# Query transposes set inside the query product of cross attention, and the recurrence's keys taken from logarithms

## The chip, the cores and the metric

The kernel runs on one core of a Trainium2 chip. The metric is the device time of one execution in microseconds (us). TensorE (PE) multiplies and transposes, VectorE (DVE), ScalarE (ACT) and GpSimd (POOL) work element by element, SyncE (SP) issues weight loads. PEld is TensorE's weight load, shown on a row of its own.

## The reference

Two layers of an encoder trunk on 512 tokens of width 1024, in float32. Each layer has a token mixer (a gated linear recurrence with 4 heads beside a sparse attention), a cross attention into 256 memory tokens, and a mixture of 16 experts. Two parts matter here. The recurrence, per head:

```python
log_f = jnp.logaddexp(jnp.log(lb), jnp.log1p(-lb) + jax.nn.log_sigmoid(z))
k = (1.0 - lb) * jax.nn.sigmoid(-z)
b = jnp.cumsum(lfb, axis=2)
diff = b[:, :, :, None, :] - b[:, :, None, :, :]
decay = jnp.exp(jnp.where(causal, diff, -jnp.inf))
scores = jnp.einsum('bhtk,bhsk,bhtsk->bhts', qb, kb, decay)
o_intra = jnp.einsum('bhts,bhsv->bhtv', scores, vb)
new_state = exp(b_last) * state + einsum('bhsk,bhsv->bhkv', kb * exp(b_last - b), vb)
```

And the cross attention, with 4 heads of 128:

```python
q = rms_norm((h @ w_q).reshape(bsz, seq, X_HEADS, X_DH), qn_gain)
logits = jnp.einsum('bshd,bmhd->bhsm', q, k) * (X_DH ** -0.5)
p = jax.nn.softmax(logits, axis=-1)
o = jnp.einsum('bhsm,bmhd->bshd', p, v).reshape(bsz, seq, X_WIDTH)
return o @ w_o
```

## The kernel before

Tokens go in T = 4 tiles of 128; the width of 1024 is K = 8 steps of 128. Every engine runs its own written order, and semaphores tie them. TensorE's results go through 8 banks in turn, in the one order of `products()`; a product may open its bank when the product 8 places earlier has been emptied, by the engine that `ON_VECTOR` names, and `EMPTIED` holds each engine's order of emptying. A float32 `matmul` call shows as two records in the trace, a `transpose` call as one.

**Recurrence.** For each of 4 heads, the 512 tokens on the free axis, TensorE runs 7 levels (`HALVES` = 64, 32, ..., 1) and one diagonal product. Level n multiplies keys (`KLS`) by queries (`QLS`), 8 records (L778). Ahead of each level stand 2 calls, 4 records, of a projection of the next head (`side_steps`, L759). After level 6 come 4 transposes of `XX` ("kdT", L622), the diagonal product, the state products "dS" (L790) and the output products (L799 from `SCT`, L804 from the state `ST`), and then the next head. Who makes the operands:
- ScalarE makes from a gate product the `E1` = exp(-z), `L1` = ln(1 + E1), `L2` = ln(1 + lb E1) and `S1` = exp(-L1) (L1213 to L1218, the function `forget`).
- VectorE subtracts L1 from L2 (L1751), sums it along the tokens into `BB` in 4 scans (L1757), and makes the keys `KK` = E1 (1 - lb) S1 (L1794) and queries `QQ` (L1797).
- For level n VectorE writes BB minus its value at the middle of each block (L1770). ScalarE takes the exponential of both halves with opposite signs (L1253, L1254). VectorE multiplies the second half by QQ (L1778), GpSimd the first half by KK (L1454). VectorE copies the level's scores under a mask (L1787).
- At a head's end VectorE writes BB minus its last value (L1822), ScalarE makes three exponentials (L1267 to L1269), GpSimd makes `XX` = KK times the third (L1460), and TensorE transposes it. VectorE's scans for the next head wait for these exponentials (semaphore "ends"), and behind them stand L1787 for the diagonal product, L1832, and the state steps (L1836, L1839), which TensorE awaits.

**Cross attention.** TensorE's order is: query product of tile 0, the last token transposes, query product 1, transposes of queries 0, logits of tile 0, query product 2, transposes of queries 1; then for each tile the transposes of the probabilities, the next tile's logits (L880), the values (`attend_x`), and query product 3 or the output projection, with the remaining query transposes behind them. A query product is 8 calls, 16 records. All these matmuls but the logits have the helper's line L615, all transposes L622. After a query product ScalarE copies it to `TOK` (L1116), takes four squares with sums (L1094) and two small steps (L1098, L1100); VectorE then scales it (L1918, `queries_x`), TensorE transposes it, ScalarE copies the transposes to `QT` (L1116), and the logits may start. VectorE takes the peaks of the logits (`peak_x`, L1922, L1924), ScalarE the exponentials (L1320), VectorE normalises (L1929, L1932).

Of the kernel before, what the change touches and what calls it, by code (L numbers as in the profile page):

```python
# [8 lines left out]
ALU = mybir.AluOpType  # L9
# [4 lines left out]
P = 128  # L14
# [3 lines left out]
HEADS, DH = 4, 128  # L18
# [125 lines left out]
def cross_products():  # L144
# [58 lines left out]
ON_VECTOR = ("hT", "hxT", "hfT", "q", "lv", "dS", "lg", "pv", "xa", "xo", "pxT", "xx", "rt", "rank")  # L203
# [10 lines left out]
for h in range(1, HEADS):  # L214
    EMPTIED["dve"].remove(("q", h))
    EMPTIED["dve"].insert(EMPTIED["dve"].index(("dS", h - 1)) + 1, ("q", h))

# [23 lines left out]
    "forget", "queries",  # L241
# [75 lines left out]
def hybrid_block(nc, x, mem, positions, w_in, b_wqb, b_wqidx, w_out, x_wq, x_wk, x_wv, x_wo,  # L317
                 w_re, w_gu, w_dn, colparams, rowparams, lb_raw, freqs, ident, masks, zeros, out):
    ctx = ExitStack()
    with ctx:  # L320
# [72 lines left out]
        one_lb = sb("one_lb", [HEADS])  # L393
# [10 lines left out]
        E1, L1, L2, S1 = (XC[:, 512 * n:512 * n + 512] for n in range(4))  # L404
# [10 lines left out]
        BB, KK, QQ, SCT, KDT, XX = (AB[:, 512 * n:512 * n + 512] for n in range(6))  # L415
# [33 lines left out]
        rn_o = take_small(T * HEADS).rearrange("p (t n) -> p t n", t=T)  # L449
        widx = take_small(T * IDX_HEADS).rearrange("p (t n) -> p t n", t=T)  # L450
# [131 lines left out]
        def _(pe):  # L582
# [5 lines left out]
            with pe.Fori(0, DEPTH) as L:  # L588
# [176 lines left out]
                for h in range(HEADS):  # L765
                    for n in range(LEVELS + 1):
# [152 lines left out]
                qx_transposes(0)  # L919
# [3 lines left out]
                qx_transposes(1)  # L923
                for t in range(T):
# [9 lines left out]
                    if t == 0:  # L934
                        queries_x(3)
                        used()
                        qx_transposes(2)
# [123 lines left out]
        def _(act):  # L1061
# [22 lines left out]
            with act.Fori(0, DEPTH) as L:  # L1084
# [122 lines left out]
                act.wait_ge(sem["lb_ready"], 1)  # L1207

                def forget(h):
# [938 lines left out]
```

## Time and profile before

| | |
|---|---|
| median of 3 runs | 1534.87 us (1533.2 to 1535.02) |
| the profiled execution | 1534.87 us, its span 1533.3 us |
| TensorE busy | 1360.1 us, 89% of the span |
| VectorE busy | 705.4 us, 46% |
| ScalarE busy | 477.6 us, 31% |
| GpSimd busy | 147.6 us, 10% |
| cross attention's query part | 442.6 to 488.4 us, and 1190.2 to 1235.9 us |
| recurrence | 236 to 346 us, and 985 to 1094 us |

A timeline merges neighbouring instructions of one line into one row. The record of a matmul reaches past the start of the next by the length of the pipeline, so the time that a group takes of TensorE is the distance from its start to the start of the next group, where nothing waits. A bracket at the end of a row is the idle time before it and the instruction that ended it.

### The profile page before, as it was taken

What the parts mean: (1) busy time and instruction counts of PE and PEld (TensorE: products, weight loads), DVE (VectorE), ACT (ScalarE), POOL (GpSimd) and SP (SyncE); (2) the same over time, 40 slices, a digit from 0 to 9 for tenths busy, and PEclk for the clock granted to TensorE, in tenths of its full rate; (3) what the DMA queues carried; (4) which work ended last, traced back from release to release, by engine and by line L of the source; (5) the groups of instructions that cost most, each with busy time, mean ns of one, the idle gap of its engine ahead of it and who ended that gap; (6) DMA issues with size and microseconds to landing.
All of it is one profiled execution on the core that took longest, in us unless ns stands there. A gap on an engine that the chain in (4) does not pass through costs nothing. (4 is left out here: it accounts for less than half of the span.)

```text
span 1533.3 us, 15275 instructions
## 1 busy us (share of the span) xinstructions
PE 1360.1 (89%) x4737; PEld 737.8 (48%) x4738; DVE 705.4 (46%) x1597; ACT 477.6 (31%) x1281; POOL 147.6 (10%) x191
## 2 busy tenths in 40 slices
PE   5999998998998929999799999998899894799992
PEld 2544545665545614444355444455564453344441
DVE  3263798976423321111134539989672244112112
ACT  4434714544223301111143345345431322011110
POOL 1100002220000020100020000122100001100002
PEclk9999999999999959999999999999999897799997
DMA  9771310004112156999762130100402024499975
GB/s 310 294 295 55 110 55 1 1 1 165 55 55 110 56 192 227 353 383 356 267 235 71 55 110 0 55 1 1 165 1 99 11 110 159 169 346 345 345 279 192
DMA packets 92920, 233.56 MB, mean 152 GB/s; under 512 B 8433, under 2 KB 11057, under 8 KB 92849
## 3 DMA queue, kind: packets, MB, share of 16 engines
q1 hardware_dynamic: 70688, 159.18, 28.7%
q0 software_dynamic: 18304, 67.15, 11.3%
q10 hardware_dynamic: 3856, 6.35, 1.3%
q8 instruction: 36, 0.59, 0.2%
q14 instruction: 36, 0.29, 0.1%
HBM read 188.62 MB, written 44.04 MB: 152 GB/s over the span
## 5 line engine op out<-in xcount | busy, mean ns | idle before, releaser
L615 PE MATMUL bank<-ring,HT 128*128 128x512 f32 (+1 forms) x1184 | 510.1, 585 | 11.2 <-DVE QT L2085 4.0
L615 PEld LDWEIGHTS bank<-ring,HT 128*128 128x128 f32 x1184 | 223.5, 193 | 261.5 <-issue 242.9
L2076 DVE TENSOR_TENSOR QT<-KT,bank 128x256 f32<-128x256 f32 x32 | 13.5, 421 | 236.9 <-ACT KT L1380 236.9
L615 PE MATMUL bank<-ring,XC 128*128 128x512 f32 x256 | 119.5, 607 | 0.9 <-issue 0.9
L615 PE MATMUL bank<-AR,QT 128*128 128x512 f32 x256 | 115.6, 594 | 1.6 <-DVE QT L2085 1.0
L1380 ACT ACTIVATE KT<-bank 128x256 f32<-128x256 f32 x32 | 12.3, 385 | 261.5 <-PE bank L615 261.5
L759 PE MATMUL bank<-HT,ring 128*128 128x512 f32 x192 | 91.4, 599 | 0.0
L994 PE MATMUL bank<-idn,XC 128*128 128x128 f32 x256 | 35.0, 282 | 46.3 <-DMA XC<-expert_tokens 46.3
L1388 ACT ACTIVATE HT<-bank 128x512 f32<-128x512 f32 x64 | 38.2, 597 | 105.6 <-PE bank L615 105.6
L615 PEld LDWEIGHTS bank<-AR,QT 128*128 128x128 f32 x256 | 46.1, 190 | 49.6 <-issue 48.1
L615 PEld LDWEIGHTS bank<-ring,XC 128*128 128x128 f32 x256 | 46.8, 195 | 45.3 <-issue 45.3
L994 PEld LDWEIGHTS bank<-idn,XC 128*128 128x128 f32 x256 | 31.2, 146 | 62.5 <-DMA XC<-expert_tokens 46.7
L1906 DVE TENSOR_TENSOR X<-X,bank 128x512 f32<-128x512 f32 x32 | 22.0, 687 | 85.4 <-PE bank L615 85.4
L1787 DVE COPY_PREDICATED AR<-mask,bank 128x512 f32<-128x512 uint8 x64 | 46.6, 728 | 26.5 <-PE bank L778 26.4
L1115 ACT ACTIVATE AR<-bank 128x512 f32<-128x512 f32 x44 | 26.2, 596 | 103.9 <-PE bank L615 73.3
L2070 DVE TENSOR_TENSOR HT<-bank,cols 128x512 f32<-128x512 f32 x64 | 41.2, 682 | 34.5 <-PE bank L994 34.5
L615 PE MATMUL bank<-ring,KT 128*128 128x512 f32 x128 | 56.4, 593 | 0.0
L1611 DVE TENSOR_TENSOR HT<-bank,cols 128x512 f32<-128x512 f32 x48 | 30.7, 684 | 53.7 <-PE bank L622 53.7
L1470 POOL DMA_INDIRECT expert_tokens<-XC,slots x16 | 15.6, 976 | 405.5 <-DVEq L2034 401.3
L1677 DVE SCALAR_TENSOR_TENSOR TOK<-TOK,small,rows 128x128 f32<-128x128 f32 x64 | 18.2, 347 | 77.9 <-ACT small L1100 77.9
L1726 DVE MATCH_REPLACE8 SC<-small,SC 128x256 f32<-128x256 f32 (+2 forms) x96 | 51.2, 540 | 0.0
L1197 ACT ACTIVATE AR<-bank 128x256 f32<-128x256 f32 (+2 forms) x96 | 44.5, 496 | 18.9 <-PE bank L726 15.9
(276 smaller groups left out, 1980.0 us busy)
## 6 DMA issues: line engine op xcount, KB each, us to landing
ring<-in_w_gu SPq DMA_DIRECT2D x32, 2048.0 KB, 12.4
AR<-in_w_dn SPq DMA_DIRECT2D x32, 1024.0 KB, 14.7
ring<-in_w_in SPq DMA_DIRECT2D x12, 2048.0 KB, 9.2
XC<-expert_tokens POOLq DMA_DIRECT2D x32, 512.0 KB, 7.5
expert_outputs<-HT POOLq DMA_DIRECT2D x32, 512.0 KB, 6.5
expert_tokens<-SC POOLq DMA_DIRECT2D x6, 2048.0 KB, 23.1
ring<-in_w_out SPq DMA_DIRECT2D x4, 2048.0 KB, 7.9
ring<-in_x_wk SPq DMA_DIRECT2D x2, 2048.0 KB, 10.7
```

What stands on the lines that cost most here:

```text
L615: last = nc.tensor.matmul(bank, a, b, start=n == 0, stop=n == len(pairs) - 1)
L759: nc.tensor.matmul(banks[n % BANKS], a, b, start=k == 0, stop=k == K - 1)
L994: last = nc.tensor.transpose(bank[:, k * P:(k + 1) * P], XB[:, q % TURN, (4 * n + k) * P:(4 * n + k + 1) * P], idn)
L1115: ins = nc.scalar.activation(dst, bank, ACT.Copy) if scale is None else \
L1197: em.empty(nc.scalar.activation(RELU[:, n % N_RELU, 0:(t + 1) * P], bank[:, 0:(t + 1) * P], ACT.Relu), "si", t, h)
L1388: nc.scalar.activation(YB[:, q % 2, n * 512:(n + 1) * 512], banks[(at + n) % BANKS], ACT.Copy)\
L1611: em.empty(nc.vector.tensor_tensor(HT[:, 4 * n:4 * n + 4, t * P:(t + 1) * P], bank, each(cols[:, gain + 4 * n:gain + 4 * n + 4], P), ALU.m ...
L1677: own.done(nc.vector.scalar_tensor_tensor(v, v, rn_h[:, s, h:h + 1], rows[:, gain:gain + DH], ALU.mult, ALU.mult))
L1726: step_of[t] = own.done(nc.vector.match_replace(sc, top8[:, t - 1, :], sc, TAKEN))
L1787: em.empty(nc.vector.copy_predicated(out4, over(mask[:, n, :], T), bank), "lv", h, n)
L1906: em.empty(nc.vector.tensor_tensor(X[:, t, s], X[:, t, s], em.take(key, t, n), ALU.add), key, t, n)
L2070: tt(XT[:, q % 2, 4 * n:4 * n + 4, :], bank, each(gain, P), ALU.mult)\
```

## The change

It has two parts. In cross attention, a query product for tile t > 0 now holds the transposes of tile t - 1's queries between its 4th and its 5th step, and the stand-alone transposes are gone, except those of tile 3, which stand between the two halves of tile 0's output projection. On ScalarE the copies of the transposed queries move ahead of the next tile's norms; on VectorE a tile's scaling now stands behind the two peaks and ahead of the two normalisations. In the recurrence GpSimd's products go away: `BK` = BB + z + L1 is BB less the logarithm of sigmoid(-z), VectorE's difference reads BK in the first half and BB in the second, and ScalarE's exponential of the first half, with ln(1 - lb) as its bias, writes the finished keys. `KK` and `XX` are also single exponentials. The product z is now emptied by VectorE, which adds it to L1 in E1.

```diff
-    out = [("qx", 0)] + halves("hxT", T - 1) + [("qx", 1), ("qxT", 0)] + pair("lx", 0) + [("qx", 2), ("qxT", 1)]
-    out += pair("pxT", 0) + pair("lx", 1) + [("px", 0), ("qx", 3), ("qxT", 2)]
-    out += pair("pxT", 1) + pair("lx", 2) + [("px", 1)] + halves("xx", 0) + [("qxT", 3)]
+    out = [("qx", 0)] + halves("hxT", T - 1) + [("qxT", 0), ("qx", 1)] + pair("lx", 0) + [("qxT", 1), ("qx", 2)]
+    out += pair("pxT", 0) + pair("lx", 1) + [("px", 0), ("qxT", 2), ("qx", 3)]
+    out += pair("pxT", 1) + pair("lx", 2) + [("px", 1), ("xx", 0, 0), ("qxT", 3), ("xx", 0, 1)]
...
                         if n == LEVELS:
+                            pe.wait_ge(sem["keys"], h + 1)
                             pe.wait_ge(sem["kd_ready"], h + 1)
...
                 def queries_x(t):
                     emptied(pe, sem, "hxT", t, 1)
-                    token_product(("qx", t), t, w, WIDTH)
+                    if t == 0:
+                        token_product(("qx", t), t, w, WIDTH)
+                        return
+                    turned, bank = open_bank("qxT", t - 1), open_bank("qx", t)
+                    for k in range(K):
+                        if k == K // 2:
+                            pe.wait_ge(sem["qx_ready"], t)
+                            for h in range(HEADS):
+                                last = nc.tensor.transpose(turned[:, h * P:(h + 1) * P],
+                                                           TOK[:, (t - 1) % 2, h * P:(h + 1) * P], idn)
+                            close(last)
+                        last = nc.tensor.matmul(bank, HT[:, k, t * P:(t + 1) * P], w[:, k, :], start=k == 0,
+                                                stop=k == K - 1)
+                    close(last)
...
                         project_x(2 * t - 2)
-                        project_x(2 * t - 1)
                         if t == 1:
                             qx_transposes(3)
-                        else:
+                        project_x(2 * t - 1)
+                        if t == 2:
                             ffn_transposes(0)
...
-                    em.empty(nc.scalar.activation(E1, bank, ACT.Exp, scale=-1.0), "f", h)
-                    act.wait_ge(sem["act_emptied"], em.count)
+                    own.done(nc.scalar.activation(E1, bank, ACT.Exp, scale=-1.0))
+                    own.need()
                     own.done(nc.scalar.activation(L1, E1, ACT.Ln, bias=1.0))
-                    own.done(nc.scalar.activation(L2, E1, ACT.Ln, bias=1.0, scale=lb[:, h:h + 1]))
-                    own.need()
-                    nc.scalar.activation(S1, L1, ACT.Exp, scale=-1.0).then_inc(sem["forget"], 1)
+                    nc.scalar.activation(L2, E1, ACT.Ln, bias=1.0, scale=lb[:, h:h + 1]).then_inc(sem["forget"], 1)
+
+                def keys(h):
+                    act.wait_ge(sem["b_ready"], h + 1)
+                    if h:
+                        act.wait_ge(sem["product"], PRODUCTS.index(("lv", h - 1, LEVELS)) + 1)
+                    nc.scalar.activation(KK, E1, ACT.Exp, scale=-1.0, bias=c_lb[:, h:h + 1]).then_inc(sem["keys"], 1)
...
                         act.wait_ge(sem["diff"], h * (LEVELS + 1) + n + 1)
-                        own.done(nc.scalar.activation(d[:, :, 0, :], d[:, :, 0, :], ACT.Exp, scale=-1.0))
                         nc.scalar.activation(d[:, :, 1, :], d[:, :, 1, :], ACT.Exp).then_inc(sem["decay"], 1)
+                        if n >= 2:
+                            act.wait_ge(sem["product"], PRODUCTS.index(("lv", h, n - 2)) + 1)
+                        elif h:
+                            act.wait_ge(sem["product"], PRODUCTS.index(("kdT", h - 1)) + 1)
...
+                        nc.scalar.activation(k[:, :, 0, :], d[:, :, 0, :], ACT.Exp, scale=-1.0,
+                                             bias=c_lb[:, h:h + 1]).then_inc(sem["kL"], 1)
+                        if n == 2:
+                            keys(h)
...
                     act.wait_ge(sem["diff"], (h + 1) * (LEVELS + 1))
+                    act.wait_ge(sem["product"], PRODUCTS.index(("lv", h, LEVELS - 2)) + 1)
+                    nc.scalar.activation(XX, EQ, ACT.Exp, scale=-1.0, bias=c_lb[:, h:h + 1]).then_inc(sem["kd_ready"], 1)
...
-                    own.done(nc.scalar.activation(e_end, BB.rearrange("p (t i) -> p t i", t=T)[:, :, P - 1], ACT.Exp))
-                    nc.scalar.activation(EQ, EQ, ACT.Exp, scale=-1.0).then_inc(sem["ends"], 1)
+                    nc.scalar.activation(e_end, BB.rearrange("p (t i) -> p t i", t=T)[:, :, P - 1], ACT.Exp)\
+                        .then_inc(sem["ends"], 1)
...
                 queries_x(0)
+                queries_transposed(0)
                 queries_x(1)
-                queries_transposed(0)
                 exponentials_x(0)
                 exponentials_x(1)
+                queries_transposed(1)
                 queries_x(2)
-                queries_transposed(1)
...
-                        nc.gpsimd.tensor_tensor(v[0], v[1], v[2], ALU.mult).then_inc(sem["kL"], 1)
...
-                    nc.gpsimd.tensor_tensor(XX, KK, EQ, ALU.mult).then_inc(sem["kd_ready"], 1)
...
                     dve.wait_ge(sem["forget"], h + 1)
-                    return own.done(nc.vector.tensor_tensor(L2, L2, L1, ALU.subtract))
+                    own.done(nc.vector.tensor_tensor(L2, L2, L1, ALU.subtract))
+                    em.empty(nc.vector.tensor_tensor(E1, em.take("f", h), L1, ALU.add), "f", h)
+                    return own.count, em.count
...
                         own.done(nc.vector.tensor_tensor_scan(BB[:, s], ones, L2[:, s], 0.0, ALU.mult, ALU.add))
+                    own.need()
+                    dve.wait_ge(sem["dve_emptied"], made[1])
+                    nc.vector.tensor_tensor(BK, BB, E1, ALU.add).then_inc(sem["b_ready"], 1)
...
-                        ref = b[:, :, half - 1:half].broadcast_to((P, SEQ // (2 * half), 2 * half))
-                        return nc.vector.tensor_tensor(d, b, ref, ALU.subtract)
+                        d, k, b = (halves(a, half) for a in ((DE, EQ)[n % 2], BK, BB))
+                        (part, blocks, two, last) = k.ap
+                        both = bass.AP(k.tensor, k.offset, [part, blocks, (two[0] + SEQ, 2), last])
+                        ref = b[:, :, 0, half - 1:half].unsqueeze(2).broadcast_to((P, SEQ // (2 * half), 2, half))
+                        return nc.vector.tensor_tensor(d, both, ref, ALU.subtract)
...
-                    nc.vector.scalar_tensor_tensor(KK, E1, one_lb[:, h:h + 1], S1, ALU.mult, ALU.mult)\
-                        .then_inc(sem["b_ready"], 1)
...
-                def softmax(t):
+                def softmax(t, queries=None):
                     peak_x(2 * t)
                     peak_x(2 * t + 1)
+                    if queries:
+                        queries_x(queries)
                     normalised_x(2 * t)
                     normalised_x(2 * t + 1)
...
                 queries_x(0)
-                queries_x(1)
-                softmax(0)
-                queries_x(2)
+                softmax(0, 1)
                 transposed_x(0)
                 transposed_x(1)
-                softmax(1)
-                queries_x(3)
+                softmax(1, 2)
```

## Rows read from the trace of the kernel before

**Rows 1.** Waits of TensorE, whole span: engine, line, releaser, us, times, longest.

```profile
PE bank L880 <- ACT QT L1116: 14.6, 6, 3.2
```

**Rows 2.** Timeline of TensorE, cross attention, first layer: start, length, engine, instruction.

```profile
442.60 7.03 PE L615 MATMUL bank<-ring,HT 128*128 128x512 f32 x16
...
449.47 0.60 PE L622 MATMUL bank<-idn,TOK 128*128 128x128 f32 x4
...
453.26 3.78 PE L880 MATMUL bank<-KXT,QT 128*128 128x256 f32 x8 [3.19 <-ACT QT L1116]
...
468.81 2.92 PE L880 MATMUL bank<-KXT,QT 128*128 128x256 f32 x8 [2.31 <-ACT QT L1116]
...
481.42 0.63 PE L622 MATMUL bank<-idn,TOK 128*128 128x128 f32 x4 [0.30 <-PE bank L615]
...
484.74 1.99 PE L880 MATMUL bank<-KXT,QT 128*128 128x256 f32 x8 [1.82 <-ACT QT L1116]
486.57 1.95 PE L615 MATMUL bank<-CB,VX 128*128 128x128 f32 x16
488.35 7.03 PE L615 MATMUL bank<-ring,KT 128*128 128x512 f32 x16
495.22 0.60 PE L622 MATMUL bank<-idn,TOK 128*128 128x128 f32 x4
495.66 1.04 PE L622 MATMUL bank<-idn,CB 128*128 128x128 f32 x8
496.60 1.99 PE L880 MATMUL bank<-KXT,QT 128*128 128x256 f32 x8
```

**Rows 3.** The same stretch as a window: length, busy us, clock, DMA.

```profile
442.60:488.35 45.75, 38.13 (x134) 23.26 (x133) 14.81 (x32) 18.11 (x71) 0.00 (x0) 0.89 0.12 43
```

**Rows 4.** Timelines of VectorE and ScalarE in that stretch.

```profile
444.92 0.69 DVE L1918 TENSOR_TENSOR TOK<-TOK,small 128x512 f32<-128x512 f32 x1 [1.26 <-ACT small L1100]
...
449.73 0.69 ACT L1116 ACTIVATE TOK<-bank,small 128x512 f32<-128x512 f32 x1 [4.85 <-PE bank L615]
...
452.42 0.21 ACT L1100 ACTIVATE small<-small 128x4 f32<-128x4 f32 x1
```

**Rows 5.** Timeline of TensorE, recurrence, heads 0 to 1.

```profile
259.01 1.88 PE L759 MATMUL bank<-HT,ring 128*128 128x512 f32 x4
...
261.36 0.66 PE L622 MATMUL bank<-idn,AR 128*128 128x128 f32 x4 [0.47 <-POOL AR L1460]
...
263.82 1.13 PE L799 MATMUL bank<-AR 128*128 128x128 f32 x8 [0.19 <-DVE AR L1787]
...
265.56 0.91 PE L804 MATMUL bank<-ST,CB 128*128 128x128 f32 x6 [0.61 <-DVE ST L1839]
...
268.92 1.16 PE L778 MATMUL bank<-CB 128*128 128x128 f32 x8 [0.74 <-DVE CB L1778]
```

**Rows 6.** Timeline of VectorE, the same stretch.

```profile
257.22 0.67 DVE L1751 TENSOR_TENSOR XC<-XC 128x512 f32<-128x512 f32 x1
...
259.83 2.38 DVE L1757 TENSOR_TENSOR_SCAN AR<-ones,XC 128x128 f32<-128x128 f32 x4
...
265.93 0.75 DVE L1794 SCALAR_TENSOR_TENSOR AR<-XC,one_lb 128x512 f32<-128x512 f32 x1
...
267.92 0.95 DVE L1778 TENSOR_TENSOR CB<-AR,CB 128x256 f32<-128x256 f32 x1
```

**Rows 7.** Timelines of ScalarE and GpSimd, the same stretch.

```profile
259.17 0.61 ACT L1269 ACTIVATE CB<-CB 128x512 f32<-128x512 f32 x1
...
259.86 1.45 POOL L1460 TENSOR_TENSOR AR<-AR,CB 128x512 f32<-128x512 f32 x1 [4.13 <-ACT CB L1269]
```

**Rows 8.** Timelines, start of the second layer's recurrence: GpSimd, TensorE.

```profile
989.00 0.91 POOL L1454 TENSOR_TENSOR CB<-AR,CB 128x256 f32<-128x256 f32 x1
...
990.00 1.13 PE L778 MATMUL bank<-CB 128*128 128x128 f32 x8 [2.90 <-DVE CB L1778]
```

**Rows 9.** Source view of line L1778: durations min/median/max in ns.

```profile
L1778 DVE TENSOR_TENSOR CB<-AR,CB x32: 409/418/984, 239.0 to 1081.9; 128x256 f32<-128x256 f32 x32
```

More of the change, by code:

```diff
@@ L240 @@
     "sigma_g", "g_ready",
-    "forget", "queries",
+    "forget", "queries", "keys",
     "b_ready",
@@ L403, in hybrid_block @@
         OAB = XC.rearrange("p (k t) -> p k t", k=2 * HEADS)
-        E1, L1, L2, S1 = (XC[:, 512 * n:512 * n + 512] for n in range(4))
+        E1, L1, L2, KK = (XC[:, 512 * n:512 * n + 512] for n in range(4))
         G = XC[:, 2048:4096].rearrange("p (t n) -> p t n", t=T)
@@ L414, in hybrid_block @@
         SC_ODD = AB[:, N_RELU * SEQ:(N_RELU + 1) * SEQ]
-        BB, KK, QQ, SCT, KDT, XX = (AB[:, 512 * n:512 * n + 512] for n in range(6))
+        BK, BB, QQ, SCT, KDT, XX = (AB[:, 512 * n:512 * n + 512] for n in range(6))
         SIGMA = TOK[:, 0, :]
@@ L1207, in _ @@
                 act.wait_ge(sem["lb_ready"], 1)
+                own.done(nc.scalar.activation(c_lb, lb, ACT.Ln, bias=1.0, scale=-1.0))
                 def forget(h):
@@ L1440, in _ @@
                 gate(1)
-                for h in range(HEADS):
-                    for n, half in enumerate(HALVES):
-                        v = [a.rearrange("p (b two i) -> p b two i", two=2, i=half)[:, :, 0, :] for a in (KLS[n % 2], KK, (DE, EQ)[n % 2])]
-                        pool.wait_ge(sem["decay"], h * LEVELS + n + 1)
-                        pool.wait_ge(sem["b_ready"], h + 1)
-                        if n >= 2:
-                            pool.wait_ge(sem["product"], PRODUCTS.index(("lv", h, n - 2)) + 1)
-                        elif h:
-                            pool.wait_ge(sem["product"], PRODUCTS.index(("kdT", h - 1)) + 1)
-                        if h * LEVELS + n:
-                            pool.wait_ge(sem["kL"], h * LEVELS + n)
-                        else:
-                            pool.wait_ge(sem["levels_zero"], 1)
-                        nc.gpsimd.tensor_tensor(v[0], v[1], v[2], ALU.mult).then_inc(sem["kL"], 1)
-                    if h + 1 == HEADS:
-                        gate(T - 2)
-                    pool.wait_ge(sem["ends"], h + 1)
-                    pool.wait_ge(sem["product"], PRODUCTS.index(("lv", h, LEVELS - 2)) + 1)
-                    pool.wait_ge(sem["kL"], (h + 1) * LEVELS)
-                    nc.gpsimd.tensor_tensor(XX, KK, EQ, ALU.mult).then_inc(sem["kd_ready"], 1)
-                    if h + 1 == HEADS:
-                        gate(T - 1)
-                    pool.wait_ge(sem["kd_ready"], h + 1)
+                gate(T - 2)
+                gate(T - 1)
                 pool.wait_ge(sem["rows_scaled"], T)
@@ L1597, in _ @@
                 em = Emptier(dve, "dve", sem, banks)
-                own.done(nc.vector.tensor_copy(lb, lb_all.rearrange("p l h -> p (l h)")[:, bass.ds(L * HEADS, HEADS)]))
-                own.need()
-                nc.vector.tensor_scalar(one_lb, lb, -1.0, 1.0, ALU.mult, ALU.add).then_inc(sem["lb_ready"], 1)
+                nc.vector.tensor_copy(lb, lb_all.rearrange("p l h -> p (l h)")[:, bass.ds(L * HEADS, HEADS)])\
+                    .then_inc(sem["lb_ready"], 1)
                 def scale_tokens(t):
@@ L1787, in level_scores @@
                         em.empty(nc.vector.copy_predicated(out4, over(mask[:, n, :], T), bank), "lv", h, n)
-                    own.need()
+                    dve.wait_ge(sem["b_ready"], h + 1)
                     diff(0).then_inc(sem["diff"], 1)
@@ L1820, in _ @@
                     dve.wait_ge(sem["kL"], h * LEVELS + LEVELS - 1)
-                    b = BB.rearrange("p (t i) -> p t i", t=T)
-                    nc.vector.tensor_tensor(EQ.rearrange("p (t i) -> p t i", t=T), b,
+                    b, k = (a.rearrange("p (t i) -> p t i", t=T) for a in (BB, BK))
+                    nc.vector.tensor_tensor(EQ.rearrange("p (t i) -> p t i", t=T), k,
                                             b[:, :, P - 1:P].broadcast_to((P, T, P)), ALU.subtract).then_inc(sem["diff"], 1)
```

23 lines of the change are left out of this document (11 added, 12 removed).

## The prediction

> **What bounds the kernel now.** TensorE is busy for 89% of the span, so a change pays only where TensorE stands still or runs at its lower clock. I read TensorE's waits first: one line, the logits of cross attention (L880), waits six times, 14.6 us in all, for the copy of the transposed queries [rows 1]. Then I read TensorE's timeline there [rows 2]. The reader should see a pattern: a query product ends, its transposes run at 449.47 or 481.42, and the logits start only at 453.26, 468.81 and 484.74, with a bracket of idle time each. Six waits are three for each layer; the second layer's stretch repeats the first's, so I cost one layer and double it. Then I took the stretch as a window: 45.75 us with a mean granted clock of 0.89 [rows 3]. The clock matters as much as the idle time: eight records of logits last 3.78 us at 453.26 against 1.99 us at 484.74 [rows 2]. TensorE's clock has two levels, 1.2 and 2.4 GHz, and behind the two longer waits it is at the lower one. Last I read the three other engines around a head's change in the recurrence [rows 5 to 7].
>
> **Part 1, cross attention: what the stretch costs without waits.** Distances between starts at full clock give each piece [rows 2]: a query product of 16 records 6.87 us (442.60 to 449.47), four transposes 0.44 (495.22 to 495.66), eight transposes of probabilities 0.94 (495.66 to 496.60), a tile's logits 1.83 (484.74 to 486.57), a tile's values 1.78 (486.57 to 488.35). The stretch from 442.60 to 488.35 holds three products, three query transposes, two probability groups, three logits and two values: 20.61 + 1.32 + 1.88 + 5.49 + 3.56 = 32.86 us. The wait for TensorE's own product at 481.42 (0.30 in its bracket, about 0.47 between starts, for a release of weights) stays: 33.33. Against 45.75 that is 12.42 us for a layer, 24.8 for both. This counts the idle time and the slow clock together, since an engine that is fed without a gap gives no reason for a fall: the rows show it low behind the waits of 3.19 and 2.31 us and not behind the one of 1.82 [rows 2].
>
> Does the new order hide every wait? A query tile is ready this long after its product: ScalarE starts 0.26 us behind (449.47 to 449.73), ends its small steps at 452.63, and VectorE needs 0.69: 3.9 us [rows 2, 4]. Half a product gives only 3.43 us, but something lies ahead of it each time.
> - Tile 0: its product ends at about 441.73 (the next eight transposes take 0.87 ahead of 442.60), VectorE has it at 445.61 [rows 4], and the middle of product 1 is 442.60 + 3.43 = 446.03. Margin 0.42 us, the smallest.
> - Tile 1: product 1 ends at 442.60 + 6.87 + 0.44 = 449.91. The logits of tile 0 follow (1.83), and half of product 2: 455.17. The queries are ready by ScalarE at 453.1, and VectorE's two peaks, now ahead of them in its queue, each cost 0.69 + 0.17 and end at about 452.9; ready at 453.8. Margin 1.4 us.
> - Tile 2: product 2 ends at 459.0; probabilities, logits and values (0.94 + 1.83 + 1.78) and half a product put the transposes at 467.0, readiness is at 463.6. Margin 3.4 us.
> - Tile 3: its transposes move between halves of a projection. Ready at 475.4, wanted at 478.9.
>
> ScalarE's copies of the transposed queries (0.69 each) start right behind the transposes and are over 2.7 us before the logits, since half a product of 3.43 us stands between. The three moved copies now sit ahead of the next norms, but end before the next product does. The probabilities' normalisation, now behind the query scaling, is 0.69 us later and is not wanted until the running product ends; it has over 2 us. No DMA is moved, and SP's and GpSimd's queues are not touched here. The weight slots are released by the same products, earlier by what the stretch saves.
>
> **Part 2, recurrence.** In the levels TensorE has its side projections and level products back to back, so the removal of GpSimd's 56 level products is worth nothing inside them. What counts is a head's change, three for each layer (the last head has none), and a layer's first level.
> - TensorE, before: four side records from 259.01 take 1.72 us (4 of the 0.43 us that 6.87 / 16 gives), so it stands from 260.73 until GpSimd's XX lets the transposes start at 261.36: 0.63 us [rows 5, 7]. Now XX is one exponential, about 0.61 to 0.69 us long, directly behind the difference. That wait goes.
> - VectorE is late next. Behind L1751 it now adds z and L1 (the same shape, 0.67), which delays the difference, ScalarE's exponentials and so the scans from 259.83 to 260.50. The scans take 2.38 and then BK 0.67 more: L1787 can begin at 263.5, where it took place 0.88 us ahead of the row at 263.82, so at 262.94. TensorE's L799 and L804 are 0.54 us later [rows 5, 6].
> - Behind L804, six records (0.7) and four side records (1.72) from 265.56 end at about 268.0, and the next level starts at 268.92: a gap of 0.9 us, ended by L1778. The chain loses L1794 (0.75) and L1778 shrinks from 0.95 to the 0.41 of an undisturbed one [rows 6, 9], so the gap closes: 0.9 - 0.54 = 0.36 us gained at a change, six changes, 2.2 us. Bounds: nothing gained and 0.2 lost if the two new operations lie fully on the path, 0.9 if none does: +1 to -5 us.
> - First level: TensorE starts 0.09 us behind GpSimd's product [rows 8]; that product (0.91) goes, and ScalarE's key exponential is done before L1778. I take 0.9 us for each layer, 1.8; it may be 0.6 to 1.5.
> - ScalarE trades one for one: S1 and the third exponential against KK and XX, and its level exponentials keep their size but get a bias from memory. The nearest rows, 0.69 us with a scale from memory and 0.61 without [rows 4, 7], price this at 0.08 us. At a change two such operations (XX and the first level's keys) could lie on the path: 2 x 6 x 0.08 = 1.0 us at most. I leave it out of the sum, because after the change VectorE and TensorE's own side records end last there, and keep it in the range. The new wait for the level product two before stands in ScalarE's queue ahead of the next level's exponentials and of VectorE's L1778; that product is over by then, by more than one level.
>
> The Trainium skill (ScalarE: Activation LUTs, What ACT_TABLE_LOAD costs) puts each operand that is one value per partition in memory at about 93 ns more, which speaks against the keys as exponentials with a bias: twelve such operations on the path would be 1.1 us, an estimate from that page, and the sum below would be 27.7 in place of 28.8.
>
> **Sum.** 24.8 + 2.2 + 1.8 = 28.8 us. The profiled execution took 1534.87 us, which is also the median (its span is 1533.3, with 1.6 us around it): 1534.87 - 28.8 = 1506.1 us.
>
> **Rivals.**
> - Recurrence gives back. The additions cost all their 1.34 us at each change and relief for L1778 does not come: about 0.5 lost six times instead of 2.2 gained, and 0.5 a layer at the start: 24.8 - 3 + 1 = 22.8, 1512. For it: L799 and L804 already wait for VectorE [rows 5]. Against: 0.75 goes from the same queue.
> - The query transposes come too soon. If the readiness of tiles 1 and 2 slips by 3 us against my schedule, the waits return at half size, 2 to 4 us a layer: about 1513. For it: the margin of 0.42 at tile 0. Against: 1.4 and 3.4 at the others.
> - More than forecast. The clock also falls at other places behind waits; a shorter wait at a first level or another phase can spare a fall of 1 to 2 us in each layer: 1503.
> - The time does not come through: the experts' stage waits for weights that do not come earlier. Then 24.8 are lost again there, 1530. For it: nothing in the rows; the window's DMA share is 0.12 [rows 3].
> - Slower. VectorE's difference (56 of them, 512 wide) now jumps between two blocks. If that doubled it, by 0.67 (L1751's length as the price) [rows 6], and VectorE became the bound of each level, 56 x 0.67 = 37.5 us would be added: 1543.6. It decides from 0.57 us a level, above which the time is over 1534.87 + 3.1. Against it: L1778, strided at every level, has its minimum and median nearly equal, 409 and 418 ns [rows 9].
>
> **How the numbers follow.** Forecast 0.68 (1502.5 to 1509.5), recurrence gives back 0.11, too soon 0.07, more 0.08, does not come through 0.03, slower 0.03. The range, 1501 to 1513.5, holds the forecast, most of the first and of the third rival and half of the second. A measurement of this kernel tells about 0.2% (3.1 us) from no change. Faster 0.95, same 0.02, slower 0.03.
>
> **What would show it.** Right: no wait of L880 for QT; the stretch from the second product of cross attention to the first projection 33 to 34 us with a clock of 1.00 in both layers; L622 in its middle; no wait of L622 for XX; L799 0.5 us later against the level 6 product; a next head's first level 0.3 to 0.4 earlier; levels as far apart as before. Wrong: a new wait of L615 or L622 for TOK at a product's middle, a VectorE row at the head's change over 1 us later, or a difference (now at another line) over 0.7 us.

## The result, and the profile after

The changed kernel takes 1497.32 us, median of 4 runs (1492.77 to 1497.96), against 1534.03 (1530.42 to 1535.02, 4 runs) for the kernel before: a ratio of 0.9758, interval 0.9733 to 0.9784. The forecast was 1506.1 with a range from 1501, so the direction was right and the gain was larger than the range allowed. The profiled execution took 1497.96 us, 36.9 less than that of before; the sum had 28.8.

The page of the changed kernel, its head and its first part:

```profile
span 1496.4 us, 15111 instructions
...
PE 1345.8 (90%) x4737; PEld 733.8 (49%) x4738; DVE 690.7 (46%) x1603; ACT 483.7 (32%) x1283; POOL 90.2 (6%) x127
```

TensorE's busy time fell by 14.3 us although it does the same work: that is clock. The rest of the gain is idle time.

Waits of TensorE, whole span (us, times, longest):

```profile
PE bank L807 <- DVE ST L1853: 4.8, 8, 0.6
PE bank L781 <- DVE CB L1795: 4.5, 2, 2.3
...
PE bank L802 <- DVE AR L1804: 3.1, 8, 0.4
```

The wait of [rows 1] has no successor: the logits, now L897, are not in this view. Timeline of TensorE in the first layer's cross attention, for [rows 2]:

```profile
438.96 3.60 PE L887 MATMUL bank<-ring,HT 128*128 128x512 f32 x8
442.40 0.60 PE L884 MATMUL bank<-idn,TOK 128*128 128x128 f32 x4
...
446.27 1.89 PE L897 MATMUL bank<-KXT,QT 128*128 128x256 f32 x8
...
467.46 1.06 PE L624 MATMUL bank<-idn,CB 128*128 128x128 f32 x8 [0.30 <-PE bank L887]
468.36 1.89 PE L897 MATMUL bank<-KXT,QT 128*128 128x256 f32 x8
```

The transposes (L884) stand in the middle of a product without a bracket, and every logits row is 1.89 us long, where two of before's had 3.78 and 2.92. The same stretch of both layers as windows (length, then busy time of each engine, clock, DMA share, GB/s), for [rows 3]:

```profile
438.97:471.88 32.91, 32.61 (x135) 19.99 (x134) 14.59 (x31) 17.92 (x71) 0.00 (x0) 1.00 0.10 29
1166.28:1199.21 32.93, 32.63 (x135) 20.01 (x134) 14.60 (x31) 17.95 (x71) 0.00 (x0) 1.00 0.09 28
```

32.9 us at a clock of 1.00, forecast 33.33. TensorE at the first change of heads, for [rows 5]:

```profile
258.25 1.05 PE L781 MATMUL bank<-CB 128*128 128x128 f32 x8
...
260.86 0.60 PE L624 MATMUL bank<-idn,AR 128*128 128x128 f32 x4
...
263.52 1.13 PE L802 MATMUL bank<-AR 128*128 128x128 f32 x8 [0.44 <-DVE AR L1804]
265.25 0.91 PE L807 MATMUL bank<-ST,CB 128*128 128x128 f32 x6 [0.60 <-DVE ST L1853]
...
267.71 1.05 PE L781 MATMUL bank<-CB 128*128 128x128 f32 x8
```

Level 6 of the kernel before, the start of the same piece:

```profile
258.12 1.05 PE L778 MATMUL bank<-CB 128*128 128x128 f32 x8
```

The transposes of XX at 260.86 have no bracket any more. From level 6 (258.25) to the next head's level 0 (267.71) it is 9.46 us; before it was 10.80 (258.12 to 268.92 [rows 5]): 1.34 us less at a change, where the sum had 0.36. VectorE there, for [rows 6]:

```profile
257.95 0.69 DVE L1763 TENSOR_TENSOR XC<-bank,XC 128x512 f32<-128x512 f32 x1
...
260.64 1.37 DVE L1770 TENSOR_TENSOR_SCAN AR<-ones,XC 128x128 f32<-128x128 f32 x4 [0.31 <-ACT small L1300]
262.05 0.69 DVE L1773 TENSOR_TENSOR AR<-AR,XC 128x512 f32<-128x512 f32 x1
```

The four scans take 1.37 us. They took 2.38 before, and the sum kept that.

**Where the 36.9 us are.** Starts of TensorE's rows cut both executions into stages. The output mix runs from the first row of L814 (now L817) to the last, and cross attention from there to the router's L963 (now L977). The differences are:

| stage | saved, us | in the sum |
|---|---|---|
| cross attention, layers 1 and 2 | 12.91 + 12.65 | 24.8 |
| levels and changes of heads | 4.31 + 4.31 | 2.2 |
| first level | 0.63 + 0.63 | 1.8 |
| output mix of the token mixer | -0.57 + 1.97 | none |
| ahead of the recurrence, first layer | -0.73 | none |
| all the rest | 0.8 | none |

So the miss of 8.1 us is 6.4 at the changes of heads, 0.8 in cross attention, and the rest outside the sum, less 0.5 at the first levels.

### The profile page after: what moved, and what is told of

Read it like the earlier page. It is cut to its first block, busy times and chain, and to the rows that moved or that the text cites. A ratio compares the mean times of both kernels' runs of the same rounds, so it can differ in the third digit from the quotient of the medians.

```text
span 1496.4 us, 15111 instructions
## 1 busy us (share of the span) xinstructions
PE 1345.8 (90%) x4737; PEld 733.8 (49%) x4738; DVE 690.7 (46%) x1603; ACT 483.7 (32%) x1283; POOL 90.2 (6%) x127
## 4 chain that ended last, share of the span: by engine, by line
PE 84%; issue 5%; DVE 4%; ACT 2%; DMA 2%; POOL 1%; POOLq 0%; DVEq 0%; SPq 0%; ACTq 0%
PE bank L617 58%; PE bank L761 6%; PE bank L624 4%; PE bank L781 3%; PE bank L728 3%; PE bank L887 3%; PE bank L650 2%; PE bank L1008 2%; PE bank L817 1%; PE bank L725 1%; PE bank L897 1%; POOL expert_tokens L1481 1%; DVE AR L1804 1%; DMA expert_tokens<-XC,slots 1%; PE bank L807 0%
## 5 line engine op out<-in xcount | busy, mean ns | idle before, releaser
L617 PE MATMUL bank<-ring,HT 128*128 128x512 f32 (+1 forms) x1088 | 465.0, 582 | 11.2 <-DVE QT L2098 4.0
L617 PEld LDWEIGHTS bank<-ring,HT 128*128 128x128 f32 x1088 | 204.1, 192 | 239.2 <-issue 221.0
L1008 PEld LDWEIGHTS bank<-idn,XC 128*128 128x128 f32 x256 | 31.2, 146 | 62.0 <-DMA XC<-expert_tokens 46.2
L2098 DVE COPY QT<-bank 128x256 f32<-128x256 f32 x32 | 13.6, 424 | 76.5 <-PE bank L1027 76.5
```

The source lines that it names most:

```text
L617: last = nc.tensor.matmul(bank, a, b, start=n == 0, stop=n == len(pairs) - 1)
L1008: last = nc.tensor.transpose(bank[:, k * P:(k + 1) * P], XB[:, q % TURN, (4 * n + k) * P:(4 * n + k + 1) * P], idn)
```

## The experiments

Theory A: the parts are what the sum says, and the missing time is the scans', which a product of GpSimd (L1460) had held up in the kernel before. Theory B: it is the clock, or cross attention gave more than its stage shows. Each run was made beside runs of the kernel before on its own chip; medians are set against those.

**The repetition, and each part alone.** `cross_only` is the kernel before with the hunks of cross attention, `rec_only` with those of the recurrence.

```diff
 # cross_only: before, and
-    out = [("qx", 0)] + halves("hxT", T - 1) + [("qx", 1), ("qxT", 0)] + pair("lx", 0) + [("qx", 2), ("qxT", 1)]
+    out = [("qx", 0)] + halves("hxT", T - 1) + [("qxT", 0), ("qx", 1)] + pair("lx", 0) + [("qxT", 1), ("qx", 2)]
...
 # rec_only: before, and
-                    nc.scalar.activation(S1, L1, ACT.Exp, scale=-1.0).then_inc(sem["forget"], 1)
+                    nc.scalar.activation(KK, E1, ACT.Exp, scale=-1.0, bias=c_lb[:, h:h + 1]).then_inc(sem["keys"], 1)
...
```

> The changed kernel once more beside the others on the same chip, as their measure. The same span within 0.3%, 1493 to 1499 us, and the same stage lengths: recurrence 104.5 and 102.8 us, the scans at a change of heads 1.37 us for four. What may differ is how long the clock stays low behind the 2.85 us wait after the recurrence: in the first profile it cost the first layer about 2.5 us more than the second. If the clock's place is an accident, other layers show it here; if it belongs to the program, the same layer does.

> The kernel before with the cross attention part of the change alone (the transposes inside the query products, ScalarE's and VectorE's new orders there). My theory: this part gives 25.6 us, the sum that the two traces show between the output mix and the router in both layers (12.9 and 12.7), so about 1534 - 25.6 = 1508.5 us, and the recurrence's stretches keep their 109.4 and 107.8 us. Rival, the prediction's own split: 24.8 us here, which is too near to be told apart by the total; the rival that matters is that the two parts help each other (a part of the 36.7 us that appears only with both), which expects under 23 us here.

> The kernel before with the recurrence part of the change alone (keys as exponentials of logarithms, nothing left on GpSimd but the gates). My theory: each recurrence loses 4.9 us as in the changed kernel, so the total is 9.9 us shorter, about 1524 us, give or take 2 for where the clock falls behind the recurrence; cross attention keeps its waits of 14.6 us. The prediction's term was 4.0 us in all, 1530. Rival: the two parts need each other, and this one alone gives 4 or less.

Against 1535.18 us for the kernel before: after_again 1499.19 (0.9767, 0.9751 to 0.9783), cross_only 1507.5 (0.9817, 0.9801 to 0.9834), rec_only 1517.47 (0.9881, 0.9855 to 0.9906). So 27.7 and 17.7 us, together 45.4, where both at once give 36.0. cross_only came out as expected, and 24.6 us of its gain lie in its own stages. rec_only is 6.5 us shorter than expected: the recurrence's stages give the 9.9 us that were expected, and more came from elsewhere. The parts overlap by 9.4 us, which neither theory had said. The place is the stage of cross attention, 143.2 us in rec_only and 146.5 before, though nothing of it was changed. Its timeline in rec_only, first layer:

```profile
449.21 3.52 PE L883 MATMUL bank<-KXT,QT 128*128 128x256 f32 x8 [3.18 <-ACT QT L1119]
...
463.22 2.00 PE L883 MATMUL bank<-KXT,QT 128*128 128x256 f32 x8 [2.31 <-ACT QT L1119]
```

The waits are those of [rows 2] to 0.01 us (3.19 and 2.31), but the second logits last 2.00 us in place of 2.92. The windows of the kernel before from its first logits, the product behind them, and the second logits on:

```profile
453.26:456.83 3.57, 3.57 (x8) 2.85 (x9) 0.95 (x3) 0.53 (x3) 0.00 (x0) 0.50 0.00 0
456.83:465.02 8.19, 8.19 (x17) 3.48 (x16) 2.48 (x6) 1.51 (x7) 0.00 (x0) 0.84 0.00 0
468.81:474.08 5.27, 5.27 (x24) 4.77 (x25) 4.03 (x11) 2.04 (x8) 0.00 (x0) 0.68 0.02 3
```

and the same pieces in rec_only:

```profile
449.21:452.57 3.36, 3.36 (x9) 2.72 (x10) 0.96 (x3) 0.32 (x1) 0.00 (x0) 0.54 0.00 0
452.57:459.43 6.86, 6.86 (x17) 2.99 (x16) 2.47 (x6) 1.72 (x8) 0.00 (x0) 1.00 0.00 0
463.22:466.83 3.61, 3.61 (x24) 3.41 (x25) 3.25 (x9) 1.48 (x7) 0.00 (x0) 1.00 0.02 5
```

Equal waits, but before the clock stays at its lower level into the next product (0.84) and falls again at the second logits (0.68), and in rec_only neither. So 3.2 us a layer, 6.5 of the 9.4, are slow clock that either part takes away, and that can be saved only once. The other 2.9 lie in small amounts in other stages and between executions, and I can't place them. Why the fall is shorter when the first logits come 4 us earlier stays open too.

after_again also asked which layer has the longer output mix. It is the first in the result and in after_again (48.8 and 48.9 us, the other layer 46.2) and the second in after_five below (48.9 and 46.2). In the longer one the clock stays at its lower level for longer, and which layer that is does not belong to the program.

**GpSimd beside the scans.** The changed kernel, with one operation on a spare tile at each change of heads, released by the exponential ahead of the scans:

```diff
                 gate(1)
+                for h in range(HEADS - 1):
+                    pool.wait_ge(sem["ends"], h + 1)
+                    own.done(nc.gpsimd.tensor_tensor(ROT, ROT, ROT, ALU.mult))
+                    own.need()
                 gate(T - 2)
...
 # scan_beside_one has in its place
+                    own.done(nc.gpsimd.tensor_scalar(ROT, ROT, 1.0, None, ALU.mult))
```

> The changed kernel with one more multiplication on GpSimd at each change of heads, 512 wide with two inputs from memory, started by the same signal as VectorE's scans, its result used by nobody. My theory: the scans were 2.38 us long in the kernel before because one of the four stood behind GpSimd's XX product, and not because scans take 0.6 us; so here the four take about 2.4 us again in place of 1.37, L802 and all behind it come 1.0 us later at six changes, and the total is about 6 us more than the changed kernel's, 1503. Rival: the scans became shorter because BB lies at another address or the sums are fed otherwise; then the scans stay at 1.37 us and the total within 1 us of the changed kernel's.

> The changed kernel with a GpSimd operation beside the scans at each change of heads, 512 wide as in the run before, but with one input from memory in place of two. If GpSimd's whole hold on the memory interface delays a scan, the four scans take about 2 us or more again and the total is 3 to 6 us over the changed kernel's. If it is the two inputs that do it, they stay near 1.4 us and the total is within 1 us.

The source view of the scans (min/median/max in ns): the kernel before, the changed one and scan_beside_two:

```profile
L1757 DVE TENSOR_TENSOR_SCAN AR<-ones,XC x32: 390/394/1426, 232.1 to 1062.6; 128x128 f32<-128x128 f32 x32
```

```profile
L1770 DVE TENSOR_TENSOR_SCAN AR<-ones,XC x32: 391/398/891, 233.4 to 1041.8; 128x128 f32<-128x128 f32 x32
```

```profile
L1774 DVE TENSOR_TENSOR_SCAN AR<-ones,XC x32: 391/394/1198, 233.1 to 1046.6; 128x128 f32<-128x128 f32 x32
```

The median is the same in all; the longest one is not. The changed kernel's longest, 891, is no scan of a change of heads: it is the first of a layer, beside the gate product. The second scan of the change from head 0 to 1, alone, in the kernel before and in scan_beside_one:

```profile
260.16 1.42 DVE L1757 TENSOR_TENSOR_SCAN AR<-ones,XC 128x128 f32<-128x128 f32 x1
```

```profile
258.53 0.77 DVE L1774 TENSOR_TENSOR_SCAN AR<-ones,XC 128x128 f32<-128x128 f32 x1
```

The added operation and the four scans in scan_beside_two:

```profile
258.70 1.21 POOL L1475 TENSOR_TENSOR ROT<-ROT 128x512 f32<-128x512 f32 x1 [18.53 <-ACT small L1300]
```

```profile
258.65 2.17 DVE L1774 TENSOR_TENSOR_SCAN AR<-ones,XC 128x128 f32<-128x128 f32 x4 [0.31 <-ACT small L1300]
```

The scans take 2.17 us in place of 1.37, and each layer's levels and changes grow by 2.39 us, 0.80 a change: all of the delay comes through to TensorE. scan_beside_two is 1507.54 us (0.9819, 0.9802 to 0.9835), 8.4 over after_again; 4.8 are these six changes, and 4.8 more lie in the second layer's cross attention, which took 138.6 us instead of 133.9 (below), while small differences elsewhere give the rest back. scan_beside_one, beside 1531.15 for the kernel before, is 1500.15 (0.9787, 0.9753 to 0.982). Its scans take 1.74 us and its second layer's levels 1.08 more, 0.36 a change: an operation with one input delays them too, by less than half as much. That lies between its two expectations, about 2 us or more and near 1.4. Theory A holds: one scan of four stood behind GpSimd.

**The margins of cross attention.** Two versions of the changed kernel: one puts VectorE's old order back, the other sets the transposes at a quarter of the product.

```diff
 # old_vector_order
-                softmax(0, 1)
+                queries_x(1)
+                softmax(0)
+                queries_x(2)
...
 # turn_k2
-                        if k == K // 2:
+                        if k == K // 4:
```

> The changed kernel with VectorE's old order in cross attention: a tile's query scaling ahead of the other tile's peaks and of the copies of the transposed probabilities. My theory, from the forecast's schedule: the scaling of tile 2 waits for its product and holds back the copies of the probabilities, which the values of tile 0 await: wanted 19.2 us behind the stretch's start, ready 22.0, so 2.8 us of wait in two places of each layer, 11 us in all, and more if the clock falls behind them: 1508 to 1516. Rival: the order on VectorE is worth nothing once the transposes are inside the products: 1497.

> The changed kernel with the query transposes after the 2nd step of a query product and not after the 4th, 1.72 us earlier. My theory takes the forecast's margins as right: 0.42, 1.4 and 3.4 us. So tile 0 waits 1.3 us, tile 1 0.3, tile 2 nothing: 1.6 us a layer, 3.2 in all, about 1500.5. If the margins were larger than forecast by 1 us or more, there is no wait and the time is 1497; if ScalarE and VectorE really deliver later than forecast, the waits are longer than 1.6 us a layer.

old_vector_order took 1509.87 us (0.984, 0.9804 to 0.9876, beside 1531.15), 11 to 13 more than the changed kernel's 1497 to 1499 on the other chips. The profiled execution is the longest of its four, 1515.30 us (1505.83 to 1515.30). VectorE there:

```profile
458.18 0.69 DVE L1932 TENSOR_TENSOR TOK<-TOK,small 128x512 f32<-128x512 f32 x1 [4.64 <-ACT small L1114]
458.79 1.28 DVE L1952 COPY CB<-bank 128x512 f32<-128x512 f32 x2
```

The scaling of the third tile waits for its norms, and the copies of the probabilities' transposes, which the values need, stand behind it; in the changed kernel they start at 455.94. TensorE there, and at the router:

```profile
460.13 2.05 PE L617 MATMUL bank<-CB,VX 128*128 128x128 f32 x16 [2.37 <-DVE CB L1952]
...
474.46 2.05 PE L617 MATMUL bank<-CB,VX 128*128 128x128 f32 x16 [1.88 <-DVE CB L1952]
...
519.48 6.86 PE L617 MATMUL bank<-wr_sb,HT 128*128 128x20 f32 x32
```

Two waits, 2.53 and 2.04 us between starts, are 4.6 a layer, somewhat less than was expected. The other 4 us a layer are in the router's narrow products, 6.86 us here and in the changed kernel 3.83:

```profile
514.17 3.83 PE L617 MATMUL bank<-wr_sb,HT 128*128 128x20 f32 x32
```

No bracket stands before them. The granted clock there is 0.50 in old_vector_order:

```profile
519.48:526.34 6.86, 6.86 (x33) 6.74 (x32) 0.78 (x2) 0.00 (x0) 0.00 (x0) 0.50 0.41 155
```

and 0.96 from 514.17 to 518.00 in the changed kernel. scan_beside_two has the same in its second layer (6.85 at 1248.39), which with the router's rows just ahead is its 4.8 us there. The waits are 9.2 us of both layers. The router's part, 8 us in this longest execution, cannot be as large in all four, since their median is only 11 to 13 over the changed kernel's. So the move on VectorE is a needed half of this part, to which the prediction gave no worth of its own.

turn_k2 took 1503.76 us (0.9812, 0.9778 to 0.9846). TensorE there:

```profile
437.00 0.66 PE L884 MATMUL bank<-idn,TOK 128*128 128x128 f32 x4 [1.18 <-DVE TOK L1932]
...
446.58 0.65 PE L884 MATMUL bank<-idn,TOK 128*128 128x128 f32 x4 [0.33 <-DVE TOK L1932]
```

Setting the transposes 1.72 us earlier opened waits of 1.34 and 0.49 us between starts at tiles 0 and 1, and none at tile 2, where 1.3, 0.3 and nothing were expected. That is the schedule of margins (0.42, 1.4, 3.4) of the prediction, read on the chip. The time is 3 us over the expected 1500.5. In the profiled execution the two waits make 3.7 us in both layers together, and the router's rows are 2.6 us slower again.

**The first level.** In the changed kernel ScalarE makes the second gate ahead of the first level's exponentials (236.87 to 239.13 us), and GpSimd's product for that gate lies beside VectorE's first product of a layer. `gate_later` moves ScalarE's four operations, and with them GpSimd's product, behind two levels.

```diff
                 gate(0)
-                gate(1)
...
+                        if h == 0 and n == 1:
+                            gate(1)
```

> The changed kernel with the second gate (ScalarE's four operations and GpSimd's product) behind the first two levels of the first head and not ahead of them. In the changed kernel TensorE still stands 2.3 us ahead of the first level, since ScalarE makes that gate first (236.87 to 239.13 us) although the level's difference is done at 236.65, and GpSimd's gate product lies beside L1795, which takes 1.29 us in place of 0.41. My theory: both go, TensorE starts the first level right behind its side records, 2.3 us earlier in each layer, and 4.5 us in all: about 1493, and a fall of the clock there goes too. Rival: the gate's work comes back as a wait at level 2, since ScalarE then makes it there: under 1 us gained.

The changed kernel, VectorE, and GpSimd's gate product:

```profile
239.47 1.29 DVE L1795 TENSOR_TENSOR CB<-AR,CB 128x256 f32<-128x256 f32 x1 [1.50 <-ACT CB L1274]
```

```profile
239.21 1.27 POOL L1470 TENSOR_TENSOR XC<-XC,TOK 128x512 f32<-128x512 f32 x1 [5.24 <-ACT TOK L1261]
```

Undisturbed, L1795 takes 0.43 us (at the change of heads). In gate_later TensorE goes into level 0 without a wait:

```profile
236.44 1.88 PE L761 MATMUL bank<-HT,ring 128*128 128x512 f32 x4
238.15 1.14 PE L781 MATMUL bank<-CB 128*128 128x128 f32 x8
```

1.71 us in place of 4.14. At most 0.86 of these 2.43 us is the stretch of L1795 (1.29 for 0.43); the rest is ScalarE's, whose gate held up the exponentials. The levels of the first layer take 98.66 us in place of 100.36: behind the wait there had been a slow clock too. It does not always come: the same wait has 98.7 us of levels behind it in the changed kernel's second layer and in both layers of turn_k2. The time is 1491.09 us (0.9727, 0.9694 to 0.976), 6 to 8 below the changed kernel's medians on other chips and 6.2 below it in the runs below, where both stand side by side; these stages explain 6.5 (2.43 + 1.70 in the first layer, 2.42 in the second).

**Waits that cannot be closed, filled.** Side by side, five runs each of the changed kernel and gate_later, and four each of two versions that give TensorE needless products while it would wait for the output mix (both), and at the experts' first tokens (`warm_both`).

```diff
 # warm_mix: gate_later, and
                 logits(1)
+                emptied(pe, sem, *PRODUCTS[state["n"] - BANKS])
+                for _ in range(3):
+                    nc.tensor.matmul(banks[state["n"] % BANKS], idn, HT[:, 0, :], start=True, stop=True)
...
 # warm_both: that, and
+                for _ in range(16):
+                    nc.tensor.matmul(banks[0], idn, HT[:, 0, :], start=True, stop=True)
                 tokens_transposed(0, 0, 0)
```

> The changed kernel as the measure for the three runs beside it, on the same chip: 1496 to 1500 us. Its stages as in the first two profiles: first level 4.14 us, levels 98.7 us (100.3 where the clock falls at the first level), output mix 46.2 or 48.8, the rest up to the router 133.6.

> The same kernel as gate_later, to get its interval beside the changed kernel: 2.4 us less at each first level, and no fall of the clock there (1.7 us in one layer), so 6 to 7 us less than the changed kernel, 1490 to 1492 us.

> gate_later with three more matmuls of 2.6 us in all on TensorE in each layer, put where it waits 2.85 us for the gated outputs at the recurrence's end; their result is overwritten by the next transposes and used by nobody. My theory: the differences between runs of the same stage (46.2 against 48.8 us of output mix) are the lower clock behind that wait, which falls at another time of the stage from run to run of a program, and not a transfer or a bank; so with TensorE kept at work the granted clock stays 1.00 there, and the stage takes the same time in both layers, 44 to 46 us, 3 to 7 us less in all than gate_later. Rival: the stage's length comes from the weights' transfer that runs beside it (a DMA share of 1.0); then nothing changes, or it is up to 1 us longer.

> warm_mix with sixteen more such matmuls, 13.8 us, where TensorE waits 23 us for the experts' tokens; their result is overwritten too. In the changed kernel the first expert's product there takes 9.5 us at a low clock in place of 7.0, and the eight transposes ahead of it 2.0 in place of 1.0. My theory: with the matmuls ending about 2 us before the tokens come, those run at full clock: 2.5 to 3.5 us less in each layer, 5 to 7 in all against warm_mix. Rival: the tokens come later than the matmuls end by over 3 us, the clock falls again, and nothing changes; or the matmuls run at half clock for their first part and end after the tokens come, and the time is longer.

| beside 1535.16 us | us | ratio, interval |
|---|---|---|
| after_five | 1498.23 | 0.9761, 0.9748 to 0.9775 |
| gate_later_five | 1492.08 | 0.9722, 0.9709 to 0.9736 |
| warm_mix | 1489.67 | 0.9718, 0.9699 to 0.9737 |
| warm_both | 1486.27 | 0.9685, 0.967 to 0.970 |

The same place in gate_later_five and in warm_mix, as windows of both layers:

```profile
339.00:347.00 8.00, 5.26 (x23) 4.34 (x24) 4.91 (x20) 5.62 (x19) 0.00 (x0) 0.79 0.97 361
1064.50:1073.00 8.50, 6.26 (x22) 4.86 (x23) 4.41 (x17) 5.16 (x16) 0.00 (x0) 0.50 1.02 398
```

```profile
338.00:346.00 8.00, 6.29 (x29) 3.35 (x28) 5.39 (x22) 6.00 (x21) 0.00 (x0) 1.00 0.94 344
1063.00:1071.00 8.00, 6.29 (x29) 3.30 (x28) 5.04 (x20) 5.64 (x19) 0.00 (x0) 1.00 1.00 382
```

Six needless records in a wait of 2.85 us keep the clock at 1.00, and the stage takes 45.86 us in both layers, where it had taken 46.35 and 48.56. The transfers beside it are as they were (DMA share 0.94 and 1.00), so the rival that they set its length falls. By medians the gain is 2.4 us, less than the 3 to 7 expected; the intervals of these two runs overlap, and one of warm_mix's four took 1495.65 us, so by time alone it is not shown. At the experts, warm_mix and then warm_both:

```profile
543.31 9.48 PE L617 MATMUL bank<-ring,HT 128*128 128x512 f32 x16 [0.88 <-DVE HT L2087]
```

```profile
541.77 1.04 PE L1011 MATMUL bank<-idn,XC 128*128 128x128 f32 x8
543.84 7.10 PE L617 MATMUL bank<-ring,HT 128*128 128x512 f32 x16 [1.03 <-DVE HT L2089]
```

The transposes take half the time (1.04) and the product 2.4 us less, but the transposes begin 1.31 us later than in warm_mix (541.77 for 540.46), since the needless work ended after the tokens had come. By medians that is 3.4 us against warm_mix, where 5 to 7 were expected. warm_both is the fastest version: 48.9 us below the kernel before, 12.0 below the changed one, and 5.8 below gate_later_five with intervals that do not meet.

## Why the prediction was right and wrong

**Right.** Cross attention: 24.8 forecast, 25.6 measured in its stages; 27.7 by itself, of which 24.6 in its stages. The order of bounds, the waits that go, the clock that comes back with them and the margin at each tile were as worked out. The 0.4 us a layer by which the stretch was shorter is the logits, 1.73 us between starts and not 1.83, and the transposes of the probabilities, 0.88 and not 0.94. The clock is 1.00 in both kernels there, so it is not the clock; why they are shorter stays open. At the changes of heads, the wait for XX went, L1763 delayed the scans, and the gap ahead of the next head's first level closed (0.90). The cost of a bias from memory was taken at 0.08; L1281 with one shows 0.50 us against 0.40 for L1274 without, 0.10, and the operation on XX 0.72:

```profile
266.69 0.41 ACT L1274 ACTIVATE CB<-CB 128x256 f32<-128x256 f32 x1
267.00 0.50 ACT L1281 ACTIVATE CB<-CB,small 128x256 f32<-128x256 f32 x1
```

That agrees with the 93 ns of the Trainium skill (ScalarE: Activation LUTs, What ACT_TABLE_LOAD costs). By the waits' view TensorE waits at a change of heads for VectorE and not for ScalarE, so the price is real, but the sum of 27.7 that I worked out from that page found no path to lie on.

**Wrong: "The scans take 2.38".** The step took the row of [rows 6] as the length that four scans need. It was a merged row of three at 0.39 to 0.41 us and one at 1.42, and GpSimd's L1460 stood beside it from 259.86 for 1.45 us [rows 7], a row that I had used only for the wait of TensorE. The change removes that very product. With it the scans fall to 1.37 us, so L802 comes 0.43 us earlier against level 6 (5.27 in place of 5.70) and not 0.54 later: 0.97 us at each of six changes. The term was 0.36 a change and measured 1.44 on average (8.62 / 6): 8.6 us in place of 2.2. Of the 1.44, 1.34 lie between level 6 and the next head's level 0, and 0.10 in that level itself (1.05 us long, 1.16 before). The median of 394 ns in the source view would have shown it before.

The Trainium skill (GPSIMD Engine Reference, Specifications) says that GpSimd shares its SBUF interfaces with VectorE, with contention for VectorE instructions that have two SBUF inputs. The scan reads two, and the trace agrees: 1426 ns for 390.

**Mis-sized: the first level,** 0.9 forecast, 0.63 measured. The step looked only at GpSimd's product that goes. The one that stays, the gate's, then lies beside L1795 and stretches it to 1.29 us, and ScalarE's gate operations stand ahead of the level's exponentials; gate_later shows 2.4 us a layer to be had from both.

**Missing from the sum: the clock elsewhere.** The rival "more than forecast" had the right mechanism, a spared clock fall of 1 to 2 us: the second layer's output mix gave 1.97 us, the first lost 0.57, and after_five shows it the other way round. That this came out as 1.4 us more is luck. It lacked the larger thing, the scans. The sentence that an engine fed without a gap gives no reason for a fall held in cross attention but not at the router, where old_vector_order has a clock of 0.50 with no wait ahead. None of the other rivals came: no wait for TOK, no late experts, and a difference (L1787) of 0.698 us on average over 56, which is not doubled.

## What to carry to other kernels

Before a row's length goes into a sum, compare it with the same instruction undisturbed (minimum and median of its line), and look at what the shared neighbour does beside it: an operation that is taken off GpSimd can pay a second time in VectorE's time, as here. Price a wait together with the clock behind it, but do not add the gains of two parts that stand ahead of the same fall. Where a wait can't be closed, needless products that end before it does kept the clock here; they are worth trying last, since the gain was small (2.4 and 3.4 us by medians).

## What the runs showed of the hardware

- A GpSimd multiply of 128x512 with two inputs (1.21 us in scan_beside_two, 1.45 in the kernel before) holds up one VectorE scan beside it from 0.39 to 1.20 or 1.42 us, and one of 1.27 us a VectorE product of 128x256 from 0.43 to 1.29. An operation with a single input (258.25 to 259.90 in scan_beside_one, 1.65 us) holds up a scan only to 0.77, and that scan ends at 259.30, while the GpSimd operation still runs by the trace.
- Waits of equal length cost unlike clock: 3.2 us a layer between the kernel before and rec_only.
- The clock is also low with no wait of TensorE ahead: 32 products of 128x20 took 6.86 us at 0.50 in old_vector_order and 3.83 at 0.96 in the changed kernel. What decides it is not settled by these runs.
- A fall behind a wait need not come: behind the 2.26 us ahead of the first level, the levels took 100.36 us in the changed kernel's first layer and 98.7 in both layers of turn_k2.
